# First pair of key projection units: five input tiles scaled by a power of two per token ahead of the norm, their products in own PSUM banks

### What does this kernel compute?

```python
def rmsnorm(x, g):
    xf = x.astype(jnp.float32)
    y = xf * lax.rsqrt(jnp.mean(xf * xf, axis=-1, keepdims=True) + RMS_EPS)
    return (y * g.astype(jnp.float32)).astype(x.dtype)

def shared_kv(x, norm_kv, w_kv):
    B, L, _ = x.shape
    kv = rmsnorm(x, norm_kv) @ w_kv
    k, v = jnp.split(kv, [KV_WIDTH], axis=-1)
    return (k.reshape(B, L, N_KV_HEADS, HEAD_DIM), v.reshape(B, L, N_KV_HEADS, HEAD_DIM))
```

### What does the change do?

Once the squares of five residual tiles are summed, a power of two near the reciprocal root of that partial mean is made for each token. Key tiles 0 to 4 are scaled by it, split, and multiplied for units 0 and 1 in PP; tiles 5 to 15 are scaled by the true norm and multiplied for unit 0 in BS and for unit 1 in CS. The part in PP is rescaled into x2 by VectorE and the other part added, and ScalarE copies the sums to the keys' buffer. Tiles 0 to 4 are then made once more with the true norm for units 2 to 7, and unit 2 takes its tiles in the order 5 to 15, 0 to 4. The 72 matmuls without a reader are gone, and GpSimd's loop over the residual tiles is unrolled.

```diff
 X_MAX = 2.0 ** 10
-X_OA, X_KV, X_B, X_OUT = NK, 2 * NK, 3 * NK, 4 * NK
+NE = 5
+X_OA, X_KV = NK, 2 * NK
+X_B = X_KV + NK + NE
+X_OUT = X_B + NK
+EARLY_TOP = 0x5E800000
...
+        early_root, early_back = bT[:, 0, :], bT[:, 1, :]
...
-        B2, B3 = [ctx.enter_context(nc.psum_tensor(f"B{n}", [P, 512], FP32)) for n in (2, 3)]
+        CS = ctx.enter_context(nc.psum_tensor("CS", [P, 2, 512], FP32))
+        B2, B3 = CS[:, 0, :], CS[:, 1, :]
...
-            def project(at, j, use, half, src, fresh=None, ks=(0, NK), after=None, cols=HALF, sum_at=4):
+            def project(at, j, use, half, src, fresh=None, ks=(0, NK), after=None, cols=HALF, sum_at=4, order=None):
...
-                for k in range(*ks):
-                    if k % (NK // 2) == 0:
+                order = range(*ks) if order is None else order
+                for k in order:
+                    if k % (NK // 2) == 0 or k == order[0] != ks[0]:
                         pe.wait_ge(w_ready, 2 * u + 1 + 2 * k // NK)
-                    if k == 0:
+                    if k == 0 or k == order[0] != ks[0]:
                         pe.wait_ge(pp_free[j % 2], 8 + half + use // 2)
                     if k == sum_at and after is not None:
                         v, freed = after
                         block_sum(v, j + 1, PP[(j + 1) % 2][:, 1, 300:301], freed)
-                    if fresh is not None:
+                    if fresh is not None and (order[0] == ks[0] or k < order[0]):
                         pe.wait_ge(h_ready, fresh + k + 1)
                     high, low = parts(src, k)
-                    for w, x, s_, e in ((w_high, high, k == 0, False), (w_high, low, False, False),
-                                        (w_low, high, False, k == NK - 1)):
+                    begins, ends = (0, NK - 1) if order[0] == ks[0] else (order[0], order[-1])
+                    for w, x, s_, e in ((w_high, high, k == begins, False), (w_high, low, False, False),
+                                        (w_low, high, False, k == ends)):
                         for c in range(2):
                             last = mm(PP[j % 2][:, c, 0:cols], w[:, k, :], x[:, c * cols:(c + 1) * cols], start=s_, stop=e)
...
+            def early_total():
+                pe.wait_ge(acc_done, NE)
+                tops = acc[:].bitcast(BF16)[:, 1:2 * TOK:2]
+                for c, b in enumerate((B0, B1)):
+                    last = mm(b[:, 0:HALF], ones[:].bitcast(BF16)[:, 1:2 * P:2], tops[:, c * HALF:(c + 1) * HALF], start=True,
+                              stop=True)
+                last.then_inc(ms_done, 1)
             for m in range(12, NK):
-                outa_blocks(m, 0, NK)
+                if m == NK - 2:
+                    outa_blocks(m, 0, 2)
+                    early_total()
+                    outa_blocks(m, 2, NK)
+                else:
+                    outa_blocks(m, 0, NK)
...
-            pe.wait_ge(pp_free[1], 8 + KVP // 2)
-            keep_clock(PP[1][:, 1, 0:2 * P], 72)
+            def key_pair():
+                for s in range(NK + LAG):
+                    if s == NE + 1:
+                        block_sum(U_KV + 2, 2, B2[:, 300:301])
+                    for j in range(2):
+                        k = s - LAG * j
+                        if not 0 <= k < NK:
+                            continue
+                        if k % (NK // 2) == 0:
+                            pe.wait_ge(w_ready, 2 * (U_KV + j) + 1 + 2 * k // NK)
+                        if k == 0:
+                            pe.wait_ge(pp_free[j], 8 + KVP // 2)
+                        if k == NE and j == 1:
+                            pe.wait_ge(w_step, W_STEPS * (U_KV + 2) + 1)
+                        if j == 0:
+                            pe.wait_ge(h_ready, X_KV + k + 1)
+                        out = PP[j] if k < NE else (BS, CS)[j]
+                        (w_high, w_low), (high, low) = w_parts(j), parts(O, k)
+                        for w, x, s_, e in ((w_high, high, k in (0, NE), False), (w_high, low, False, False),
+                                            (w_low, high, False, k in (NE - 1, NK - 1))):
+                            for c in range(2):
+                                last = mm(out[:, c, 0:HALF], w[:, k, :], x[:, c * HALF:(c + 1) * HALF], start=s_, stop=e)
+                        if k == NK - 1:
+                            last.then_inc(proj_done, 1)
+                        elif k == NE - 1:
+                            last.then_inc(part_done, 1)
+                        elif j == 0 and k == NK // 2 - 1:
+                            last.then_inc(pair_half, 1)
             for j in range(8):
                 if j == 0:
-                    pair(kv_unit_at, (), KVP // 2, O, X_KV, B2[:, 300:301], total_step=8)
+                    key_pair()
+                elif j == 2:
+                    v = U_KV + 3, 8 + KVP // 2 + 1
+                    project(kv_unit_at(j), j, j, KVP // 2, O, after=v, order=(*range(NE, NK), *range(NE)),
+                            fresh=X_KV + NK, sum_at=10)
                 elif j > 1:
                     project(kv_unit_at(j), j, j, KVP // 2, O, after=(U_KV + j + 1, 8 + KVP // 2 + (j + 1) // 2))
                 if j >= 5:
...
             last_head(HEADS - 1)
...
+            def key_high(s):
+                n = s % NK
+                if s == NK:
+                    act.wait_ge(part_done, 2)
+                act.wait_ge(t_ready_x, X_KV - NK + s + 1)
+                A(parts(O, n)[0], xs[:, (s + 2) % 4, :], ACT.Copy).then_inc(x_hi, 1)
             for m in range(12, NK):
                 high(m + 1)
                 if m < NK - 1:
...
                     if n >= 2:
                         act.wait_ge(acc_done, n - 1)
                     A(sqa[:, n % 2, :], H[:, n, :], ACT.Square).then_inc(sq_a, 1)
+                    if n in (11, 12, 13):
+                        key_high(n - 11)
             unit_high(kv_unit_at(1), 1, (0,))
+            key_high(3)
+            key_high(4)
             A(wjunk[:, 0:1], eps_c, ACT.Ln)
             act.wait_ge(n_dve, 2)
             A(RB[:], acc[:], ACT.Ln).then_inc(n_act, 1)
             act.wait_ge(n_act, 1)
             A(RB[:], RB[:], ACT.Exp, scale=-0.5).then_inc(n_act, 1)
+            unit_sum(kv_unit_at(2), 2)
             unit_high(kv_unit_at(1), 1, (1,))
-            for n in range(NK):
-                x_high(O, xs[:, n % 4, :], n, X_KV)
-                if n == 4:
-                    unit_sum(kv_unit_at(2), 2)
-                if n == 13:
+            for s in range(NE, NK + NE):
+                key_high(s)
+                if s == 12:
                     unit_high(kv_unit_at(2), 2, (0,), 2)
+                if s == NK - 1:
+                    unit_high(kv_unit_at(2), 2, (1,))
             unit_sum(kv_unit_at(3), 3)
+            def key_copies(j):
+                act.wait_ge(part_kept, 3 + j)
+                for rows in (slice(0, HD), slice(HD, P)):
+                    g = 2 * j + (rows.start > 0)
+                    A(kdup[0:HD, g, :], x2[rows, j, :], ACT.Copy)
+                    A(kdup[HD:P, g, :], x2[rows, j, :], ACT.Copy).then_inc(th_ready, 1)
             def kv_keep(j):
                 act.wait_ge(proj_done, NK + KVP + j + 1)
...
                         act.wait_ge(vtr_done, 4 * HEADS + j - 5)
                     A(halves(THb[:, j % 2, :]), PV(j), ACT.Copy, scale=unscale(j)).then_inc(pp_free[j % 2], 1)
-            kv_keep(0)
-            unit_high(kv_unit_at(2), 2, (1,))
-            kv_keep(1)
+            key_copies(0)
+            key_copies(1)
             for j in range(8):
                 if j > 1:
                     unit_high(kv_unit_at(j + 1), j + 1)
...
                 head_step(i, i + 1)
             head_step(HEADS - 2, HEADS - 1, split=True)
             last_head(HEADS - 1)
-            for m in range(12, NK):
+            def early_roots():
+                dve.wait_ge(ms_done, 1)
+                t = Tally(early_step)
+                t.link(dve, TS(halves(early_back), BS[:, :, 0:HALF], 1.0 / DM, EPS, ALU.mult, ALU.add))
+                t.link(dve, TS(early_back.bitcast(I32), early_back.bitcast(I32), 1, HI_EXP, ALU.logical_shift_right,
+                               ALU.bitwise_and))
+                t.link(dve, TS(early_root.bitcast(I32), early_back.bitcast(I32), -1, EARLY_TOP, ALU.mult, ALU.add))
+                t.link(dve, TS(early_back.bitcast(I32), early_back.bitcast(I32), 0x7F000000 - EARLY_TOP, None, ALU.add))
+                return t
+            def key_normed(s):
+                n = s % NK
+                dve.wait_ge(h_ready, X_KV + s - 3)
+                STT(out=xs[:, (s + 2) % 4, :], in0=H[:, n, :], scalar=GV[:, G_KV + n:G_KV + n + 1],
+                    in1=early_root if s < NE else RB[:], op0=ALU.mult, op1=ALU.mult).then_inc(t_ready_x, 1)
+            def key_low(s):
+                n = s % NK
+                dve.wait_ge(x_hi, X_KV + s + 1)
```

(118 more changed lines are left out.)

### What does the profiler show before the change?

The page is one execution under the profiler, slowest core; times in us unless marked ns, Lnnn a source line. Parts: engine busy times, 40 slices in busy tenths (PEclk is TensorE's granted clock), DMA queues, the critical chain, the costliest instruction groups (busy, mean ns, idle before and its releaser), DMA issues.

```text
span 1778.0 us, 36716 instructions
## 1 busy us (share of the span) xinstructions
PE 1730.4 (97%) x14433; PEld 1355.1 (76%) x14433; DVE 1083.8 (61%) x2347; ACT 895.7 (50%) x1369; POOL 219.0 (12%) x305
## 2 busy tenths in 40 slices
PE   6999999999999999999999999999999999999996
PEld 4888876788677867787677777887777777778885
DVE  6634636574557546774767876566766677674343
ACT  6545442453355444552335665555655556564442
POOL 1410010111011011101014202111001100011110
PEclk8999999999999999999999999999999999999998
DMA  9523322552255225542355533333223323234432
GB/s 307 153 74 96 84 54 83 167 178 78 60 166 178 72 54 172 182 152 90 111 164 175 197 95 89 89 84 106 71 79 86 83 71 82 78 101 125 116 95 101
DMA packets 270549, 204.50 MB, mean 115 GB/s; under 512 B 8116, under 2 KB 254080, under 8 KB 269136
## 3 DMA queue, kind: packets, MB, share of 16 engines
q1 hardware_dynamic: 251200, 131.71, 26.7%
q0 software_dynamic: 19232, 71.13, 11.8%
HBM read 168.05 MB, written 38.80 MB: 116 GB/s over the span
## 4 chain that ended last, share of the span: by engine, by line
PE 90%; DVE 6%; DMA 1%; ACT 1%; issue 1%; SPq 0%; POOL 0%; DVEq 0%; ACTq 0%; POOLq 0%
PE PP L609 60%; PE PP L858 8%; PE PP L638 3%; PE BS L702 3%; PE BS L512 2%; PE B L1049 2%; PE BS L762 2%; PE B L733 2%; PE B L512 1%; PE BS L1008 1%; PE PP L1142 1%; DVE W L1852 1%; PE B L784 1%; PE BS L760 1%; DVE AR L2079 1%
## 5 line engine op out<-in xcount | busy, mean ns | idle before, releaser
L609 PE MATMUL PP<-H,W 128*128 128x280 f16 (+1 forms) x8640 | 1051.8, 281 | 0.7 <-ACT AR L1563 0.7
L609 PEld LDWEIGHTS PP<-H,W 128*128 128x128 f16 x8640 | 833.5, 98 | 185.0 <-issue 20.0
L1228 ACT ACTIVATE W<-W,SCL 128x1024 f16<-128x1024 f32 x240 | 262.6, 1138 | 308.5 <-DVE SCL L1783 266.3
L1852 DVE SCALAR_TENSOR_TENSOR W<-W,SCL 128x1024 f16<-128x1024 f32 x240 | 310.6, 1304 | 132.6 <-ACT W L1228 128.0
L1217 ACT ACTIVATE wjunk<-W 128x2048 bf16<-128x2048 f32 x120 | 227.7, 1898 | 15.2 <-DMA W<-in_w_out_a 10.1
L858 PE MATMUL PP<-O,W 128*128 128x280 f16 x1536 | 189.2, 283 | 1.6 <-DVE W L1852 0.7
L858 PEld LDWEIGHTS PP<-O,W 128*128 128x128 f16 x1536 | 147.4, 98 | 41.4 <-issue 7.1
L1611 ACT ACTIVATE AR<-AR,QF 128x128 f32<-128x128 f32 x128 | 61.6, 482 | 59.7 <-DVE AR L2433 59.7
L609 PE MATMUL PP<-O,W 128*128 128x280 f16 x576 | 69.7, 282 | 0.5 <-DVE AR L2345 0.5
L2027 DVE SCALAR_TENSOR_TENSOR AR<-AR,B 128x512 f32<-128x512 f32 x32 | 23.9, 748 | 73.1 <-PE B L733 51.2
L1363 ACT COPY AR<-BS 128x512 f32<-128x512 f32 (+1 forms) x20 | 11.7, 584 | 108.6 <-PE BS L762 86.6
(11 more groups left out here) (356 smaller groups left out, 1880.1 us busy)
## 6 DMA issues: line engine op xcount, KB each, us to landing
W<-in_w_in_a SPq DMA_DIRECT2D x48, 1024.0 KB, 6.0
W<-in_w_in_b SPq DMA_DIRECT2D x32, 1024.0 KB, 6.2
out<-AR POOLq DMA_DIRECT2D x36, 512.0 KB, 4.7
AR<-in_state_gla POOLq DMA_DIRECT2D x32, 512.0 KB, 5.7
W<-in_w_out_b SPq DMA_DIRECT2D x16, 1024.0 KB, 6.0
W<-in_w_out_a SPq DMA_DIRECT2D x16, 512.0 KB, 5.3
W<-in_w_out_a SPq DMA_DIRECT2D x32, 256.0 KB, 3.9
W<-in_w_kv SPq DMA_DIRECT2D x8, 1024.0 KB, 5.9
```

Source lines behind the costliest of these rows:

```text
L609: last = mm(PP[j % 2][:, c, 0:cols], w[:, k, :], x[:, c * cols:(c + 1) * cols], start=s_, stop=e)
L1228: A(w_parts(j % 2)[0][:, ks], W[:, j % 2, ks], ACT.Copy, scale=SCL[:, j % 4, 0:1]).then_inc(w_hi, 1)
L1852: STT(out=low[:, ks], in0=W[:, j % 2, ks], scalar=SCL[:, j % 4, 0:1], in1=high[:, ks], op0=ALU.mult, op1=ALU.subtract).then_inc(w_ready, 1)
```

### How fast was the old version?

| what | value |
|---|---|
| time, median of 3 (lowest to highest) | 1779.77 us (1777.58 to 1781.75) |
| span of the profiled execution | 1778.0 us |
| PE / DVE / ACT / POOL busy | 1730.4 / 1083.8 / 895.7 / 219.0 us |
| share of PE in the chain that ended last | 90% |
| end of the last output matmul, of the mean square's matmuls | 988.08, 991.18 us |
| norm known (end of VectorE's last step on RB) | 997.23 us |
| first matmul of the key pair; its two units end | 999.91; 1023.42 and 1026.27 us |
| unit 2 runs, unit 3 runs | 1026.72 to 1038.6, 1038.6 to 1050.7 us |

### Faster or slower?

New time over old: 1.0104, so slower.

The changed kernel took 1798.09 us (median of 4, 1796.71 to 1799.56), the kernel before 1779.04 us beside it (median of 4): a ratio of 1.0104, 95% interval 1.0092 to 1.0116. It is slower by 19 us.

A forecast was written before the change was run, and what follows sets the result against it. VectorE and ScalarE were taken to set the time around the norm, TensorE elsewhere. Pair 2.7 us late, about 8 us idle in unit 2 and 4 in unit 3 made about 14, taken as 12: 1792 us, range 1784 to 1799.

The forecast's parts named there:

- both places of the loss: Ahead of the norm, about 5.8 us later; and after it, in TensorE's waits in units 2 and 3.
- Ahead of the norm: Last output unit: added VectorE and ScalarE work ends the last residual add at 993.3, norm about 5.8 us later.
- What the early products give back: Up to the pair's end: seven tile products (5.0 us) run ahead of the norm; pair ends near 1029, 2.7 us late.
- Behind the pair: Units 2 and 3: TensorE idles about 8 us for unit 3's weight sum, about 4 more at its fifth tile.
- The last step, from 14 to 12 us: Whole kernel: about 14 us lost in sum, taken as 12 because some waits may overlap better.

### Why was the prediction right, and where a term was too small?

The prediction was 1792 us with a range of 1784 to 1799, and slower at 0.89; the kernel took 1798.09, 0.9 us inside the range's upper end. The side and both places of the loss were right. The size of the first was not: the work ahead of the norm costs twice what was forecast. That the time still lies in the range is owed to its width.

- **What bounds the kernel here.** The prediction said that VectorE and ScalarE set the time around the norm, and that giving them more work in in-order queues costs more than moving TensorE's products ahead gives back. That held. TensorE was busy 3.6 us less and the kernel lost 19. The main cause is the work added to those two queues: 11.6 us until the norm is known, and 7.8 us from the norm to the fifth tile of key unit 3, each measured from marks in the two timelines. Of the 11.6 us, 7.1 went away when GpSimd's adds beside VectorE's passes were made narrow, and 4.5 stayed.
- **Ahead of the norm.** The step was: the early tiles' passes stand in front of residual adds, the last of which ends at 993.3 instead of 988.9, and the norm is 5.8 us later. The mechanism held: VectorE waited 3.12 us for tile 1's high part behind ScalarE's next weights, as forecast. But the last residual add ended at 999.3 and the norm was 11.3 us later. Nearly all of the difference had come by the last output unit's second add, which ended at 992.8 and was forecast for 987.4. The prediction let nothing be lost ahead of it, where TensorE already waited 3.9 us for three adds. The mis-sized term is VectorE's passes over SBUF, priced at what they take alone. While GpSimd added the squares, an integer pass took 1.87 us, and 0.45 us once those adds were 8 columns wide; with narrow adds the stretch to the norm shrank by 7.1 us. With the early tiles left out it shrank by 7.4 us, and with the power of two left out as well by 9.6 us. These figures overlap and can't be added: it is the same passes beside the same adds. The rule of the Trainium skill for this (SBUF — State Buffer, "Who interferes with whom") is that VectorE and GpSimd have one pair of ports in common: when VectorE runs in a two-port mode, one of them holds the pair for a whole instruction while the other is blocked, and a VectorE pass with at most one input in SBUF, outside those modes, does not contend. The trace agrees: 1.87 us is nearly 0.45 plus one add of 1.38 us, and the residual adds, whose product comes from PSUM, kept 0.80 us throughout. Which engine took the ports first is not shown: by the rows VectorE's pass starts 0.17 us ahead of the add that it meets.
- **What the early products give back.** The prediction put the pair's end 2.7 us late. It came 8.6 us late, at 1034.8; from the norm on the pair was 2.7 us shorter than before (26.3 against 29.0 us). So the seven early tile products, 5.0 us of TensorE, came with 2.7 us gained behind the norm, and with 11.3 us lost ahead of it.
- **Behind the pair.** The prediction said that TensorE waits about 8 us in unit 2 for the sum of unit 3's weights and about 4 more at unit 3's fifth tile. It waited 7.5 and 1.9. From the pair's end to that tile the kernel lost 10.5 us (26.2 where it needed 15.6), where the prediction had some 11; with the pair's gain, the loss from the norm to that tile was 7.8 us, where the sum had some 8. The cause is the second making of tiles 0 to 4: with it left out the stretch from the norm took 44.8 us, as before the change (44.7). The wait for the sum alone is not the cause. With the sum moved forward that wait vanished, and 6.1 us of waiting for unit 3's weights stood in its place; only 1.4 us came back. With the eight copies moved away too, 5.2 us did. The 7.8 and the 5.2 overlap, as remade tiles, sum and copies stand in one queue of ScalarE ahead of unit 3's weights.
- **The last step, from 14 to 12 us.** The sum of the terms was 14, and 12 was taken because some waits might overlap better. They did not, within half a microsecond: 14 and the 5.5 us missing ahead of the norm make the 19 measured. So the discount was wrong by itself.
- **The clock.** The prediction left it out. The granted clock was 0.73 and 0.69 in the 10 us stretches that hold the two longest new waits (1005 to 1015 and 1040 to 1050 us); before the change it was 1.00 throughout. Filling those waits with matmuls whose output nothing reads held it at 1.00 and brought 0.6 us between the norm and unit 3's fifth tile: TensorE only waited longer at that tile (4.14 us, not 1.88), as its slow products had been hidden behind the other two engines. It does cost where TensorE is the limit afterwards: with the sum and the copies moved, 96 matmuls behind a 4.19 us wait took 14.12 instead of 11.60 us.

Left open: some 3 us of the 5 that the filling matmuls cost in the whole kernel, and how much of the loss ahead of the norm would stay if the early passes were placed where GpSimd is idle, which was not tried.

### What carries over to other kernels?

Work moved ahead of a serial step pays only if the engines that prepare it have room there: list what each in-order engine does between the last real input and that step, and put no new pass in front of one that feeds it. Where a GpSimd pass can run beside a new VectorE pass, look in the trace for such a meeting and take that price (here 1.87 us, not 0.45). A wait that can be read off the profile may be only the place where a queue's lateness shows, so before removing it ask what the same queue does next. If a partial result has to be made again later, price the second making as a chain of dependent passes (here 2.2 us a tile), not as its busy time.

### What did the runs show of the hardware that was not expected?

- VectorE passes whose inputs all lie in SBUF were stretched while GpSimd adds of 1.38 us ran beside them: 0.45 to 1.87 us for an integer pass, 1.28 to 2.86 us for a weight pass, 0.74 to 1.96 us for a tile pass. The residual adds, with one operand in PSUM, took 0.79 to 0.80 us with and without.
- Through this, kernels that do the same ahead of the norm differ by 2 us there, by how the adds and the weight passes happen to meet (51.1 and 53.1 us).
- After TensorE had waited 2.28 and 4.19 us within one unit, the granted clock was 0.57 over the next 6 us, a mix of its two levels (1.2 and 2.4 GHz), and 1.00 after that. After a single wait of 4.15 us, with the remade tiles left out, it was 0.53 over the next 6 us; after single waits of 1.88 us (changed kernel) and 2.73 us (narrow adds) it stayed at 1.00.
